# Three PSUM banks in one round for the gated products, five in one round for all the others

**Trace summary.** The page is one execution under the profiler, slowest core; times in us unless marked ns, Lnnn a source line. Parts: engine busy times, 40 slices in busy tenths (PEclk is TensorE's granted clock), DMA queues, the critical chain, the costliest instruction groups (busy, mean ns, idle before and its releaser), DMA issues.

```text
span 1489.8 us, 23521 instructions; the slowest of 8 cores (1475.7 to 1489.8 us)
## 1 busy us (share of the span) xinstructions
PE 1306.6 (88%) x8232; PEld 725.3 (49%) x8232; DVE 779.5 (52%) x1253; ACT 513.7 (34%) x900; POOL 39.9 (3%) x73
## 2 busy tenths in 40 slices
PE   1489888376999999999999989789999999999994
PEld 0235555132555555555555545455555555555541
DVE  1156554356667544344444576766544444444477
ACT  1153366456555211111111566776211111111253
POOL 0000000100000000000000000000000000000000
PEclk9889999677999999999999999889999999999997
DMA  8771775781000401956430004042240403100033
GB/s 143 169 166 24 140 138 108 135 141 29 1 1 1 86 1 27 163 102 92 87 72 13 0 11 77 2 85 40 46 86 0 64 1 41 25 1 1 1 89 137
DMA packets 53583, 94.83 MB, mean 64 GB/s; under 512 B 11744, under 2 KB 45664, under 8 KB 46560
## 3 DMA queue, kind: packets, MB, share of 16 engines
q0 software_dynamic: 17104, 67.69, 27.0%
q1 hardware_dynamic: 36368, 25.64, 6.8%
HBM read 144.11 MB, written 8.39 MB: 102 GB/s over the span
## 4 chain that ended last, share of the span: by engine, by line
PE 65%; DVE 12%; DMA 8%; issue 6%; ACT 6%; SPq 1%; DVEq 0%; ACTq 0%; POOL 0%; POOLq 0%
PE ps L750 18%; PE ps L761 18%; PE ps L776 16%; DMA sb<-adaw 4%; DVE sb L1123 3%; DMA sb<-x 2%; PE ps L707 2%; PE ps L710 2%; PE ps L691 2%; PE ps L722 2%; DVE sb L1044 2%; PE ps L736 2%; DMA sb<-sb 1%; ACT sb L867 1%; DVE sb L1058 1%
## 5 line engine op out<-in xcount | busy, mean ns | idle before, releaser
L1123 DVE SCALAR_TENSOR_TENSOR sb<-ps,sb 128x416 f32<-128x416 f32 (+2 forms) x560 | 348.2, 639 | 34.5 <-PE ps L736 9.0
L750 PE MATMUL ps<-sb 128*128 128x416 bf16 (+2 forms) x1760 | 357.0, 345 | 0.7 <-DVE sb L1117 0.7
L776 PE MATMUL ps<-sb 128*128 128x416 bf16 (+2 forms) x1760 | 347.4, 338 | 6.7 <-DVE sb L1123 4.7
L761 PE MATMUL ps<-sb 128*128 128x416 bf16 (+2 forms) x1760 | 353.1, 342 | 0.0
L1117 DVE TENSOR_TENSOR sb<-ps,sb 128x416 bf16<-128x416 f32 (+2 forms) x220 | 128.6, 585 | 406.4 <-PE ps L761 383.7
L944 ACT ACTIVATE sb<-ps 128x416 f32<-128x416 f32 (+2 forms) x220 | 112.2, 510 | 598.2 <-PE ps L750 597.8
L761 PEld LDWEIGHTS ps<-sb 128*128 128x128 bf16 x1760 | 169.2, 97 | 145.3 <-issue 4.2
L750 PEld LDWEIGHTS ps<-sb 128*128 128x128 bf16 x1760 | 169.7, 97 | 143.2 <-issue 7.5
L776 PEld LDWEIGHTS ps<-sb 128*128 128x128 bf16 x1760 | 169.5, 97 | 142.2 <-issue 12.6
L867 ACT ACTIVATE sb<-sb 128x416 bf16<-128x416 f32 (+5 forms) x240 | 120.1, 536 | 80.5 <-DVE sb L1123 51.9
L691 PE MATMUL ps<-sb 128*128 128x416 bf16 (+3 forms) x240 | 63.6, 381 | 76.8 <-ACT sb L867 70.8
(11 more groups left out here) (65 smaller groups left out, 709.3 us busy)
## 6 DMA issues: line engine op xcount, KB each, us to landing
sb<-adaw POOLq DMA_DIRECT2D x24, 1024.0 KB, 9.2
sb<-wg POOLq DMA_DIRECT2D x8, 1024.0 KB, 10.5
sb<-wu POOLq DMA_DIRECT2D x8, 1024.0 KB, 16.5
sb<-wd POOLq DMA_DIRECT2D x8, 1024.0 KB, 20.9
sb<-x SPq DMA_DIRECT2D x4, 1664.0 KB, 13.7
sb<-w POOLq DMA_DIRECT2D x6, 1024.0 KB, 10.5
y<-sb SPq DMA_DIRECT2D x3, 1664.0 KB, 6.5
sb<-sb SPq DMA_DIRECT2D x64, 65.5 KB, 2.7
```

Source lines behind the costliest of these rows:

```text
L750: m = e.matmul(cols(pair_banks(s)[0], n), ring[slot_of(L, p)][0][:, kc, fi * 128:(fi + 1) * 128], uv(k, j, kc), start=kc == 0, stop=kc == ...
L761: m = e.matmul(cols(pair_banks(s)[1], n), ring[slot_of(L, p)][1][:, kc, fi * 128:(fi + 1) * 128], uv(k, j, kc), start=kc == 0, stop=kc == ...
L776: m = e.matmul(bank_of(s)[:, :n], ring[slot_of(L, p)][2][:, fi, do * 128:(do + 1) * 128], z[:, fi, :n], start=fi == 0, stop=fi == nf - 1)
L1123: e.scalar_tensor_tensor(xv(k, j, c), cols(bank_of(s), n), gate, xv(k, j, c), ALU.mult, ALU.add).then_inc(dve_x.sem, 1)
```

**Old kernel.**

- time, median of 3 runs: 1492.81 us (1492.73 to 1493.02)
- the profiled execution: 1491.6 us, its span 1489.8 us on the slowest core
- TensorE matmuls busy: 1306.6 us, 88% of the span
- VectorE busy: 779.5 us, 52%
- ScalarE busy: 513.7 us, 34%
- `pw1`, value half / gate half, all 320 matmuls of each: 71.3 / 65.8 us
- `g` / `u` / `dn`, all 1,760 matmuls of each: 357.0 / 353.1 / 347.4 us

**Task.**

```python
def conformer_conv(h, w1, b1, w_dw, b_dw, ln_g, ln_b, w2, b2):
    u = h @ w1 + b1                                   # D -> 2D
    a, g = jnp.split(u, 2, axis=-1)
    u = a * jax.nn.sigmoid(g)
    u = lax.conv_general_dilated(u, w_dw[:, None, :], ..., feature_group_count=D_MODEL) + b_dw   # causal, width 31
    u = jax.nn.silu(layer_norm(u, ln_g, ln_b))
    return u @ w2 + b2

def swiglu_ffn(h, w_gate, w_up, w_down):
    return (jax.nn.silu(h @ w_gate) * (h @ w_up)) @ w_down

def reference(x, c, ...):
    for i in range(2):
        sh_m, sc_m, g_m, sh_f, sc_f, g_f = jnp.split(silu(c) @ ada_w[i] + ada_b[i], 6, axis=-1)
        h = modulate(rms_norm(x, norm_mix_g[i]), sh_m, sc_m)
        y = conformer_conv(h, ...) if i == 0 else multiscale_pool(h, ...)
        x = x + (1.0 + g_m)[:, None, :] * y
        h = modulate(rms_norm(x, norm_ffn_g[i]), sh_f, sc_f)
        x = x + (1.0 + g_f)[:, None, :] * swiglu_ffn(h, ...)
    return rms_norm(x, final_g)
```

**Modification.** The two pairs go. The three banks 2, 3 and 4 make one round for single halves, in the order in which TensorE makes them, and bank 5 joins the round of the other products, which now has five. Each half waits for the reader of the half three places back, and each other product for the reader of the product five places back. The order of the steps and the two buffers `SG` of the gates stay as they are.

```diff
-        def pair_banks(s):
-            i = PAIR_I[("g",) + s[1:] if s[0] == "u" else s] % 2
-            return PSB[2 + 2 * i], PSB[3 + 2 * i]
+        HALF = [t for s in of("pw1", "g", "u") for t in ([("a",) + s[1:], ("b",) + s[1:]] if s[0] == "pw1" else [s])]
+        HALF_I = {s: i for i, s in enumerate(HALF)}
+
+        def half_bank(s):
+            return PSB[2 + HALF_I[s] % 3]
 
         def bank_of(s):
-            return PSB[(0, 1, 6, 7)[BANKED_I[s] % 4]]
+            return PSB[(0, 1, 5, 6, 7)[BANKED_I[s] % 5]]
...
-                    if i >= 4:
-                        t = BANKED[i - 4]
+                    if i >= 5:
+                        t = BANKED[i - 5]
...
-                def pair_free(s):
-
-                    i = PAIR_I[s]
-                    if i >= 2:
-                        t = PAIR[i - 2]
-                        if t[0] == "pw1":
-                            e.wait_ge(dve_u.sem, dve_u.at[t])
+                def half_free(s):
+
+
+                    i = HALF_I[s]
+                    if i >= 3:
+                        t = HALF[i - 3]
+                        if t[0] == "a":
+                            e.wait_ge(dve_u.sem, dve_u.at[("pw1",) + t[1:]])
+                        elif t[0] == "b":
+                            e.wait_ge(act_sg.sem, act_sg.at[("pw1",) + t[1:]])
+                        elif t[0] == "g":
+                            e.wait_ge(act_sg.sem, act_sg.at[t])
                         else:
-                            e.wait_ge(dve_z.sem, dve_z.at[("u",) + t[1:]])
+                            e.wait_ge(dve_z.sem, dve_z.at[t])
...
-                    pair_free(s)
-                    pa, pg = pair_banks(s)
+                    half_free(("a", oc, j))
+                    pa, pg = half_bank(("a", oc, j)), half_bank(("b", oc, j))
                     for kc in range(NCH):
                         if oc == 0:
                             e.wait_ge(dve_h.sem, dve_h.at["sc", "a1", j, kc])
                         e.matmul(pa[:, :n], w[:, kc, jj * 128:(jj + 1) * 128], HA[:, kc, a:a + n],
                                  start=kc == 0, stop=kc == NCH - 1)
+                    half_free(("b", oc, j))
                     for kc in range(NCH):
                         m = e.matmul(pg[:, :n], w[:, kc, 256 + jj * 128:256 + (jj + 1) * 128], HA[:, kc, a:a + n],
                                      start=kc == 0, stop=kc == NCH - 1)
...
-                    pair_free(s)
+                    half_free(s)
...
-                        m = e.matmul(cols(pair_banks(s)[0], n), ring[slot_of(L, p)][0][:, kc, fi * 128:(fi + 1) * 128],
+                        m = e.matmul(cols(half_bank(s), n), ring[slot_of(L, p)][0][:, kc, fi * 128:(fi + 1) * 128],
...
+                    half_free(s)
...
-                        m = e.matmul(cols(pair_banks(s)[1], n), ring[slot_of(L, p)][1][:, kc, fi * 128:(fi + 1) * 128],
+                        m = e.matmul(cols(half_bank(s), n), ring[slot_of(L, p)][1][:, kc, fi * 128:(fi + 1) * 128],
...
-                    e.activation(sg[:, :n], pair_banks(s)[1][:, :n], AF.Sigmoid, bias=b1_col(oc, 1)).then_inc(act_sg.sem, 1)
+                    e.activation(sg[:, :n], half_bank(("b", oc, j))[:, :n], AF.Sigmoid, bias=b1_col(oc, 1)).then_inc(act_sg.sem, 1)
...
-                    e.activation(sg[:, :n], pair_banks(s)[0][:, :n], AF.Silu).then_inc(act_sg.sem, 1)
+                    e.activation(sg[:, :n], half_bank(s)[:, :n], AF.Silu).then_inc(act_sg.sem, 1)
...
-                    e.scalar_tensor_tensor(uv("a1", j, oc), cols(pair_banks(s)[0], n), b1_col(oc, 0),
+                    e.scalar_tensor_tensor(uv("a1", j, oc), cols(half_bank(("a", oc, j)), n), b1_col(oc, 0),
                                            cols(SG[PAIR_I[s] % 2], n), ALU.add, ALU.mult).then_inc(dve_u.sem, 1)
...
-                    e.tensor_tensor(z[:, fi, :n], pair_banks(s)[1][:, :n], SG[PAIR_I[g] % 2][:, :n],
+                    e.tensor_tensor(z[:, fi, :n], half_bank(s)[:, :n], SG[PAIR_I[g] % 2][:, :n],
                                     ALU.mult).then_inc(dve_z.sem, 1)
```

**After the run.** Run time went up by 0.96%.

The changed kernel is slower. Its median in the first comparison was 1510.72 us of 4 runs, against 1492.91 us before; the ratio is 1.0096, with a 95% interval of 1.0061 to 1.0130. At that ratio 1492.91 us becomes 1507.2 us, 14 us more. The ratios here leave disturbed runs out, and the medians do not, so the ratios are what is compared. The same kernel timed again in the second comparison had a ratio of 1.0062 (1.0028 to 1.0096), which is 9 us; the intervals overlap.

What follows compares the result with a forecast made beforehand. It took TensorE to bound the kernel from 350 us on, and before that a chain through all engines, where the change adds waits. The sum was 1492.8 + 11 - 4, about 1499.5 us, range 1493 to 1504.

Steps and rivals of the forecast that it cites:

- The main cause: Convolution input product: the gate half reuses the previous step's value-half bank, so waits for VectorE's product; two steps' room before.
- The forecast for the first stage: First-stage tiles: third gate half starts about 1.6 us later; 5 us over three to four tiles, about 1 us for the last.
- two reciprocals ahead of it on VectorE: First stage: the product that the gate half waits for stands behind two reciprocals; second step's product ran 113.79 to 114.44 us.
- At channel group 4: Second step's gate half waits until 158.6 us behind convolution matrices; old 3.75 us bias-bank wait goes; net about 3 us.
- the later steps: Later close steps of channel groups 4 to 7 add about 2 us, which the chain passes on.
- the 4 us that the fifth bank was to give back: Other products' bank waits, 4.7, 2.3 and 1.6 us in the largest groups, 8.6 us together; 4 us counted as removed.
- no new wait that matters: Gate and up products: gate still waits for the product two steps back, up for a silu a whole step old.
- The strongest way to the other side: First stage hides most added waits behind loads and bank waits vanish whole: about 1489 us; faster by over 0.2% had 0.08.

**Why the prediction was right in its direction and short in its size.**

The prediction was 1499.5 us in a range of 1493 to 1504, with slower by over 0.2% at 0.80. The kernel became slower by a ratio of 1.0096 (1.0061 to 1.0130), about 1507 us; timed again beside other kernels, by 1.0062 (1.0028 to 1.0096), about 1502 us.

**The main cause was named and is shown.** With three banks in one round, the gate half of a convolution input product reuses the bank of the previous step's value half, which VectorE frees only with its product of that step. Before, each step waited for the product two steps back, with a whole step of TensorE's work between. TensorE now waits for that product 16 times, 18.0 us in all, and the work between its matmuls 300 and 904 takes 107.8 us in place of 97.4 (medians over the cores; matmuls are counted from 0 in TensorE's order, which is the same in all these kernels, and 300 lies in the second tile of the first stage, 600 at the start of channel group 4, 904 in channel group 5, 1500 in the convolution norm, 8231 is the last). With the two pairs kept for that product, four banks for the other products until its last step, and all else as in the change, the stretch takes 97.8 us and the kernel has a ratio of 0.9984 (0.9928 to 1.0039). With nothing but these three banks for that product, the kernel has 1.0078 (1.0061 to 1.0095). The part is enough by itself, and without it no loss can be measured.

**The terms of the loss were nearly right.** The forecast for the first stage was about 1.5 us for each of three or four tiles, 5 us in all, and 1 us for the last, 6 us together; between matmuls 300 and 600, which hold three such tiles and the last one, each of the eight cores took 6.4 us more. A tile took 16.31 us in place of 14.55, 1.76 us more: on core 4 the third gate half shifted by 1.64 us and the fourth by 0.36, less what other waits shrank. The prediction put the late product down to two reciprocals ahead of it on VectorE; the sigmoid that it reads, behind a table load of 1.28 us on ScalarE, ended only 0.1 us before them, so that without them it would have started no earlier. At channel group 4 the forecast was net 3 us; from matmul 600 to 904 the eight cores took 3.9 us more in the mean, made of one wait of 9.25 us less the waits it replaced. (The prediction let that wait end at 158.6 us, the start of the product waited for; this product ended at 159.25 us.) For the later steps the forecast was 2 us; there the gate halves wait 1.4 us in four places, and the medians from matmul 904 to 1500 grew by 1.5 us, with single cores from 6.8 us less to 2.1 us more. By the medians that is 11.9 us where 11 were forecast.

**The step that failed is the 4 us that the fifth bank was to give back by taking waits for banks away.** The prediction summed the waits for banks to 8.6 us, left out the largest group, 5.5 us of the sums of squares, and took 4 us of such waits off the time. The table has what TensorE did from the start of matmul 1500 to that of the last, in us, the mean of the eight cores. A wait is idle time of over 0.15 us ahead of a matmul. It is counted as a wait for a bank where what ended it was the reading of an earlier product in the same round of banks (gate and up halves, which have rounds of their own, stand under all waits alone). The rest of the stretch is matmuls and shorter gaps, and the last column is how long of it the granted clock was 0.50.

| | waits for banks | all waits | rest | time at 1.2 GHz |
|---|---|---|---|---|
| before | 15.0 | 67.3 | 1108.9 | 78.0 |
| after | 4.6 | 68.8 | 1104.8 | 69.4 |
| after, timed again | 5.1 | 69.5 | 1104.3 | 66.7 |
| two pairs kept for the convolution input product | 5.0 | 69.4 | 1105.4 | 70.2 |
| three banks in one round for that product alone | 15.6 | 67.0 | 1108.3 | 75.8 |
| the change with bank 5 unused | 12.8 | 65.3 | 1111.2 | 78.3 |

The waits for banks fell by 10.4 us, more than was counted, and still TensorE waited 1.5 us longer in all. The up halves, of which the prediction said that they get no new wait that matters, waited 5.6 us in five places, and the sums of squares waited 5.3 us more for the squares (41.8 to 47.1). In the longest wait of an up half, 2.7 us, the silu stood on ScalarE behind normalizations, and these behind VectorE's scalings; the sum of squares just after it, which had waited 2.8 us for its bank in the kernel before, then did not wait. One wait had taken the other's place, because the engine that was late was late for both.

So what was regained is 2.6 us in the medians from matmul 1500 to the end (1.6 us when the kernel was timed again), and no shorter wait made it: the matmuls themselves took 4.1 us less, as the granted clock was at 1.2 GHz for 69.4 us of the stretch in place of 78.0 (8.6 us less at half the clock are worth 4.3 us). All three kernels with five banks in this part have the shorter matmuls, and none of the three with four; why the clock stood lower for a shorter time there was not tried. The kernel that had this part as it was before differs from it there by 1.1 us too, so at most one or two microseconds are the bank's, and with bank 5 left unused the stretch from matmul 300 to the end was 1.3 us longer than in the change timed beside it.

**The rest of the miss is not placed.** From matmul 300 to the end the median core took 9.3 us more, which the time of the second comparison shows (9.3 us) and which lies inside the range given. The first comparison has about 5 us more than that. Of its executions of 1498.7, 1508.2 and 1513.2 us only the first left a trace. In it the core that was slowest in the second, core 6, took 1477.6 us against 1506.5 there, and the one that was slowest in the third, core 4, took 1494.9 us against 1511.4. So executions of one kernel moved single cores by 16 to 29 us, and the time is that of the slowest. Those two executions have no trace, but their granted clocks are on record: in the third, cores 4 and 5 had 0.936 and 0.938, where they had 0.951 and 0.955 in the first; in the second, core 6 had 0.948 against 0.955. What lowered them, and whether that is all of it, stays open.

**The strongest way to the other side** had been that loads hide the first stage's waits and the bank waits vanish whole. Loads did hide the waits of the gate halves ahead of matmul 300, 1.7 us: it starts at 93.7 us in both kernels, in the mean of the cores. But each core lost the same 6.4 us between matmuls 300 and 600, and what went of the bank waits came back elsewhere.

The Trainium skill, in Perfetto Trace Analysis, section Matmuls, advises that independent matmul groups rotate through different banks, so that the reading of one overlaps the matmuls of the next. The traces here agree: in the kernel after, the sigmoid at 118.79 us reads one bank while the matmuls that started at 118.53 us fill another. They add that the length of a round must leave room for the reader that comes last: both kernels use all eight banks, and moving one from a round that needed it cost 10.4 us in 600 matmuls, where the round that got it gave back less than 3 us in 6,700.

**What to carry to other kernels.**

A buffer handed on in a round is free when the last reader of its former content is done, so count for each product which engine frees the buffer it gets, where that engine's instruction stands in its own order, and how much of the waiting engine's work lies between; splitting pairs into halves made the gate half wait for a reader one step back in place of two. Where a run of eight instructions, 11.30 us together, stands in front of the reader on the freeing engine, nearly all of it becomes the wait (9.25 us here). And a shorter wait for a buffer is worth little where the engine that was late feeds the next wait as well: 10.4 us of bank waits went, and the waits together grew by 1.5 us. So count all waits of the engine that bounds the kernel, and its busy time beside them, before a gain is put down to the wait that was removed.

**What the runs showed that was not expected.**

- The waits of the gate halves were alike to a tenth of a microsecond in four traces (18.0, 18.0, 17.9 and 18.0 us, 16 times each), while the start of matmul 300 differed by more than 6 us between the cores of one execution (90.1 to 96.6 us after, 91.0 to 97.0 us before). Added waits in a fixed chain can be read far more finely than the time of the whole.
- The stretch from matmul 904 to 1500 took 98.1 and 96.9 us on cores 5 and 6 of the profiled execution after, and 104.9 to 106.9 us on the other six, so a profile of one execution can hide an effect of 8 us on a single core. On those two the sums of squares waited 14.5 and 14.2 us for the squares in this stretch and 25 to 27 us on the others, and a load of conditioning weights cost them 3.8 and 4.0 us instead. When the kernel was timed again, core 4 alone had this shape (97.1 us). What decides which core gets it was not tried.
